# Waits per chunk after transposes, an earlier gelu and diagonals, and unrolled turns for crowded experts in a two-block transformer kernel

**Trace summary.** How to read it: one execution, slowest core, us unless ns; L and a number is a source line. 1 busy time by engine, 2 the same in 40 slices (tenths; PEclk the granted TensorE clock), 3 DMA queues, 4 the chain that set the end, 5 groups by cost and what they waited for, 6 DMA issues and landing times. The chain is left out here.

```text
span 2479.4 us, 27608 instructions
## 1 busy us (share of the span) xinstructions
PE 2220.8 (90%) x9548; PEld 1596.2 (64%) x9549; DVE 1544.9 (62%) x2520; ACT 1064.3 (43%) x1569; POOL 504.2 (20%) x530
## 2 busy tenths in 40 slices
PE   7999998777777677799999989989999999999996
PEld 6998776222222222237689867768888888888885
DVE  5773247565655565432545440558898898888986
ACT  3485013121211112111734321727676776777764
POOL 0000017666666666640000000000000000000000
PEclk9999998989898988899999999989999999999998
DMA  7444529999999999996054544049999999999993
GB/s 293 162 154 153 206 81 365 377 365 371 365 383 344 374 372 369 357 359 229 33 178 154 201 165 140 30 147 315 348 344 344 343 342 356 329 339 351 343 357 110
DMA packets 354913, 678.58 MB, mean 274 GB/s; under 512 B 13504, under 2 KB 221504, under 8 KB 354688
## 3 DMA queue, kind: packets, MB, share of 16 engines
q1 hardware_dynamic: 279008, 401.24, 48.0%
q0 software_dynamic: 75808, 276.07, 29.1%
HBM read 676.21 MB, written 1.05 MB: 273 GB/s over the span
## 5 line engine op out<-in xcount | busy, mean ns | idle before, releaser
L1374 PE MATMUL psum<-weight_ring,region 128*128 128x512 f32 x1024 | 531.5, 653 | 166.5 <-issue 114.1
L2086 DVE TENSOR_TENSOR weights_low<-weight_ring,piece_hi 128x2048 fp32r<-128x2048 f32 (+1 forms) x285 | 588.5, 2109 | 49.4 <-ACT piece_hi L1135 41.9
L1374 PEld LDWEIGHTS psum<-weight_ring,region 128*128 128x128 f32 x1024 | 198.1, 205 | 499.3 <-issue 489.2
L1135 ACT ACTIVATE piece_hi<-weight_ring 128x2048 fp32r<-128x2048 f32 (+1 forms) x285 | 493.6, 1768 | 30.4 <-PE psum L1558 27.8
L1926 DVE CUSTOM_DVE_ANT_0 weight_ring<-weight_ring,psum 128x1024 f32<-128x1024 f32 x224 | 272.7, 1218 | 186.7 <-DMA weight_ring<-in_peer_u,region 136.2
L1545 PE MATMUL psum<-piece_hi,tokens_hi 128*128 128x512 f32 x704 | 285.5, 406 | 4.8 <-DVE weights_low L2086 2.7
L802 POOL DMA_INDIRECT weight_ring<-in_peer_u,region x256 | 251.7, 983 | 154.7 <-issue 70.5
L1546 PE MATMUL psum<-weights_low,tokens_hi 128*128 128x512 f32 x704 | 278.3, 395 | 0.0
L1547 PE MATMUL psum<-piece_hi,tokens_low 128*128 128x512 f32 x704 | 278.2, 395 | 0.0
L810 POOL DMA_INDIRECT weight_ring<-in_peer_v,region x256 | 243.9, 953 | 150.5 <-issue 74.1
L991 ACT ACTIVATE region<-constants,region 128x128 f32<-128x128 f32 x256 | 83.5, 391 | 340.2 <-issue 116.1
(11 more groups left out here) (303 smaller groups left out, 3369.0 us busy)
## 6 DMA issues: line engine op xcount, KB each, us to landing
weight_ring<-in_w_exp_in SPq DMA_DIRECT2D x176, 1024.0 KB, 11.7
weight_ring<-in_w_exp_out SPq DMA_DIRECT2D x48, 1536.0 KB, 7.2
weight_ring<-in_w_in SPq DMA_DIRECT2D x12, 2048.0 KB, 7.8
weight_ring<-in_w_ffn_in SPq DMA_DIRECT2D x22, 1024.0 KB, 6.7
weight_ring<-in_w_exp_out SPq DMA_DIRECT2D x8, 2048.0 KB, 8.8
weight_ring<-in_w_out SPq DMA_DIRECT2D x6, 2048.0 KB, 12.0
weight_ring<-in_w_in_fox SPq DMA_DIRECT2D x5, 2048.0 KB, 7.8
weight_ring<-in_w_ffn_out SPq DMA_DIRECT2D x6, 1536.0 KB, 6.3
```

The source lines that it names most:

```text
L1135: act.activation(dst, src, ACT.Copy).then_inc(e_hi, 1)
L1374: ins = pe.matmul(psum[:, peer_bank(t, half), :], diag[:, k, :], v_row(n)[:, 512 * half:512 * half + 512], start=(s < TILES and k == 0), s ...
L2086: dve.tensor_tensor(low_of(n), piece(n), hi_of(n).bitcast(F32), ALU.subtract).then_inc(e_low, 1)
```

**Starting point.**

| what | value |
|---|---|
| time, median of three runs | 2475.96 us |
| profiled execution: its time, its span | 2481.24 us, 2479.4 us |
| TensorE matmul, busy share of the span | 90% |
| VectorE, ScalarE, GpSimd, busy shares | 62%, 43%, 20% |
| mean granted TensorE clock, share of full speed | 0.953 |
| DMA rate in the four windows of 10 us from 400 us on | 347, 333, 334, 322 GB/s |
| DMA rate in the three windows from 450 us on | 410, 408, 404 GB/s for 450:460, 460:470, 470:480 |

**Reference program.**

```python
# block 1
h = rmsnorm(x, g_mix); proj = h @ w_in          # attention, LRU, memory attention, gates
x = x + merged @ w_out
h2 = rmsnorm(x, g_ffn)
q = h2 @ w_q; sc = q . sub_keys; idx, gate = two-stage top 16 of 128 x 128, 8 heads
x = x + sum over picks of gate * gelu(h2 . u_tab[idx]) * v_tab[idx]
x = rmsnorm(x, g_final)
# block 2, two layers
proj = x @ w_in;  x = layer_norm(ALPHA * x + mix @ w_out)
x = layer_norm(ALPHA * x + ffn(x))              # layer 0: silu(a) * b @ w_out, layer 1: 8 experts, top 2
```

**Change tried.** After a set of transposes, TensorE no longer waits for the last chunk ahead of the first product; inside that product it waits for each chunk ahead of the matmul that reads it. ScalarE does `gelu(0)` ahead of the last four copies of the queries and `diagonals(0)` between them, and takes the square roots of a layer norm ahead of the copy of the memory values. The three turns for crowded experts are written out one by one, and their counts are read into registers ahead of the last expert, in all engines.

```diff
         with eng.Fori(0, NE - 1) as e:
             body(e, e, False)
+        eng.wait_ge(routed, 2)
+        counts = [eng.value_load(over_n[0:1, i:i + 1], min_val=0, max_val=S) for i in range(OVER)]
         body(NE - 1, NE - 1, False)
-        eng.wait_ge(routed, 2)
-        with eng.Fori(0, OVER) as i:
-            n = eng.value_load(over_n[0:1, bass.ds(i, 1)], min_val=0, max_val=S)
-            with eng.If(n > P):
-                body(eng.value_load(over_e[0:1, bass.ds(i, 1)], min_val=0, max_val=NE - 1), i + NE, True)
+        for i in range(OVER):
+            with eng.If(counts[i] > P):
+                body(eng.value_load(over_e[0:1, i:i + 1], min_val=0, max_val=NE - 1), i + NE, True)
             with eng.Else():
                 skip(i + NE)
...
         best_exps(1)
-        queries(12, 15)
         gelu(0)
-        queries(15, 16)
+        queries(12, 14)
+        diagonals(0)
+        queries(14, 16)
         scores(3)
-        diagonals(0)
...
+                root()
                 memory_values(1)
-                root()
                 transposed("x3T")
...
-        def feature_major(name, w, c, src, nk):
+        def feature_major(name, w, c, src, nk, turned=None):
 
             bank = begin(name)
             for k in range(nk):
+                if turned is not None:
+                    wait_freed(pe, (turned, k))
                 ins = pe.matmul(bank[:, 0:S], w[:, k, c * P:(c + 1) * P], src[:, k, :], start=(k == 0), stop=(k == nk - 1))
...
         transposes("hT", work, 2)
-        wait_freed(pe, ("hT", KD - 1))
...
             for k in range(KD):
+                if c == 0:
+                    wait_freed(pe, ("hT", k))
                 pe.matmul(bank, hi[:, k, :], act_hi[:, k, :], start=(k == 0), stop=False)
...
             transposes(("aT", layer), x_tok, 5 + 2 * layer)
-            wait_freed(pe, (("aT", layer), KD - 1))
...
                         for k in range(KD):
+                            if f == 0 and g == 0:
+                                wait_freed(pe, (("aT", 0), k))
```

More of the change, by code:

```diff
@@ L1161, in expert @@
                 return
-            last = isinstance(b, int)
+            last = b == NE - 1 if isinstance(b, int) else False
             for j in LAST:
@@ L1221, in transposes, with token_major @@
                         end(ins, (tag, k))
-        def feature_major(name, w, c, src, nk):
+        def feature_major(name, w, c, src, nk, turned=None):
             bank = begin(name)
             for k in range(nk):
+                if turned is not None:
+                    wait_freed(pe, (turned, k))
                 ins = pe.matmul(bank[:, 0:S], w[:, k, c * P:(c + 1) * P], src[:, k, :], start=(k == 0), stop=(k == nk - 1))
             end(ins, name)
-        def token_major(name, w, t, n0, n, src, nk=KD):
+        def token_major(name, w, t, n0, n, src, nk=KD, turned=None):
             bank = begin(name)
             for k in range(nk):
+                if turned is not None:
+                    wait_freed(pe, (turned, k))
                 ins = pe.matmul(bank[:, 0:n], src[:, k, t * P:(t + 1) * P], w[:, k, n0:n0 + n], start=(k == 0), stop=(k == nk - 1))
@@ L1272, in _ @@
         transposes("memT", work, 1)
-        wait_freed(pe, ("memT", KD - 1))
         w = unit(("mem_kv", 0), KD, 512)
         for c in range(MH):
-            feature_major(("km", c), w, c, actT, KD)
+            feature_major(("km", c), w, c, actT, KD, "memT" if c == 0 else None)
         w = unit(("mem_kv", 1), KD, 512)
@@ L1348, in _ @@
         transposes("h2T", work, 3)
-        wait_freed(pe, ("h2T", KD - 1))
         pe.sem_inc(v_used, USED0)
@@ L1353, in _ @@
             for c in range(4 * g, 4 * g + 4):
-                feature_major(("pq", c), unit(("peer_q", g), KD, 512), c % 4, actT, KD)
+                feature_major(("pq", c), unit(("peer_q", g), KD, 512), c % 4, actT, KD, "h2T" if c == 0 else None)
             wait_freed(pe, ("pq", 4 * g + 3))
@@ L1382, in _ @@
         transposes("x2T", x_tok, 4, [k for k in range(KD) if pl.bank["x2T", k] in of_last_tile])
-        wait_freed(pe, ("x2T", KD - 1))
         for layer in range(2):
             if layer:
-                wait_freed(pe, ("x3T", KD - 1))
                 bank = begin(("forget",))
@@ L1389, in _ @@
                 for k in range(KD):
+                    wait_freed(pe, ("x3T", k))
                     ins = pe.matmul(bank[0:SH, 0:S], wf[:, k, :], actT[:, k, :], start=(k == 0), stop=(k == KD - 1))
@@ L1395, in _ @@
             for c in range(SH // 2 + nk):
-                feature_major(("in2", layer, c), unit(("w_in2", layer, c // 4), KD, 512), c % 4, actT, KD)
+                feature_major(("in2", layer, c), unit(("w_in2", layer, c // 4), KD, 512), c % 4, actT, KD,
+                              "x2T" if layer == 0 and c == 0 else None)
                 if c >= 1 and layer == 0:
@@ L1475, in _ @@
         for t in range(TILES):
-            token_major(("router", t), wr, t, 0, NE, actT)
+            token_major(("router", t), wr, t, 0, NE, actT, turned=("aT", 1) if t == 0 else None)
         pe.wait_ge(masked, 1)
```

**Predicted.** TensorE was taken to bound the stages around most transposes, gathers the product-key layer, VectorE's empty turns the end. Gains 6 + 5 + 4 - 1.5 + 0.5 = 14 us gave 2462 us, range 2453 to 2470.

**Effect.** New time over old: 0.9905, so faster.

The changed kernel takes 2451.73 us (median, 2449.10 to 2452.35) beside 2475.52 us for the kernel before on the same chips: a ratio of 0.9905 with a 95% interval of 0.9887 to 0.9922, 23.8 us faster.

A forecast was written before the change was run, and what follows sets the result against it.

The forecast's parts named there:

- The roots: 0.5 us said: Square roots of the layer norm, taken earlier: claimed to give about 0.5 us.
- The waits per chunk: 6 us said: TensorE's waits for the last copied chunk, 8.4 us in all: most of each goes, counted as 6 us gained.
- The gather layer: 5 us said: Product-key layer, bound by transfers: with `gelu(0)` early, dots go on about 11 us sooner; counted as 5 us gained.
- Its dots, and so the gathers of `u`, stop meanwhile: Product-key layer: VectorE's 11.71 us stand ahead of step 0's weights halts gathers; 7 us of transfer lost.
- The end: 4 us said less 1.5 for the reads: Last sum to final norm: half of VectorE's 8.14 us idle goes, 4 us; reads ahead of last expert cost 1.5 us.
- The strongest way to slower: Three reads each stall every engine 2.7 us, written-out turns save nothing, later waits absorb other gains: 2484 us; slower 0.04.

**Why the prediction was right on the sign and short on the size.**

The 23.8 us come from two things: 12.4 us from the waits per chunk and 10.1 us from taking the roots ahead of the copy of the memory values. Each was measured by making that edit alone in the kernel before. The unrolled turns add 3.0 us, and the earlier gelu and diagonals add nothing: alone they cost 1.9 us.

**The roots: 0.5 us said, 10.1 us measured.** This is the step that failed most: the term of 0.5 us had no row behind it, and the prediction took the move of one call for a detail. In the kernel before, ScalarE did two copies first, of products that TensorE still had 7.07 us to work on, and then loaded the root's table (1.28 us); VectorE waited 8.48 us for the root that stood behind them, and only then could TensorE turn the normed tokens. ScalarE did its instructions in program order, so the 0.2 us root was late by all of what the copies ahead of it waited for. With the root first, the same products cover the norm and TensorE goes on without a gap: 8.8 us in place of 16.8 us from the start of those products to the end of the transposes. Part of that, and 1.7 us in the 16 products behind the transposes (5.32 to 3.62 us), is the clock: TensorE's granted clock was 0.50 after its waits for the norm in the kernel before and 1.00 with the roots moved.

**The waits per chunk: 6 us said, 12.4 us measured.** The mechanism was right, the size half. The waits read from the profile were 8.4 us, and the prediction counted most of them. What it left out is the speed of the products around them, which often ran at the lower of TensorE's two clock levels behind an idle wait. Outside the gather layer, the waits per chunk alone cut TensorE's idle time from 81.9 to 83.9 us (three kernels without them) to 78.0 us, and its busy time on the same matmuls from 1637.2 to 1641.9 us to 1632.1 us: at least as much came from faster products as from shorter waits. The 64 products after the third set of transposes took 15.74 us behind a wait of 1.89 us and 14.05 us without it, so that the place gave 3.6 us. With three of the waits kept but filled with products that nobody reads, these 64 products took 14.05 us too, though they started no earlier, and the kernel was 3.2 us faster. That points to the idle wait as what brings the clock down, but does not prove it for every place: in one kernel the same idle wait was followed by 14.05 us, and ahead of the dense layer the clock had fallen before the wait began, while TensorE waited 3.04 us for the norm. The Trainium skill, "TensorE: Matmul & The Clock Gate", Part 1, "What's actually happening", says that a gate passes all or half of the 2.4 GHz pulses depending on how busy the engine has been; the trace agrees, with granted clocks of 1.00 and 0.50 in these stretches, 2.4 and 1.2 GHz. Not every place gave that much: ahead of the first projections the wait fell from 2.6 to 0.3 us, and 2.8 us appeared two products later, in front of a copy by ScalarE.

**The gather layer: 5 us said, -1.9 us measured.** "Its dots, and so the gathers of `u`, stop meanwhile" was nearly all wrong. VectorE's stand was there, and the early gelu removed it (0.35 us left), but GpSimd kept issuing a gather every 1.25 us during the stand: the ring of 8 `u` rows let it run on ahead of the dots. In the trace that the prediction read, with the longest stand (11.71 us), one gather waited 3.08 us in place of 0.30; in five other kernels with the old order, with stands of 7.1 to 8.7 us, none did. The rate in the 40 us concerned was 347 GB/s without the stand and 353 GB/s with a stand of 7.77 us. The low rate of 334 GB/s in the one trace at hand was put down to the stand, but three of its four windows, with 333, 334 and 322 GB/s from 410 to 440 us, lie almost wholly behind the stand, which ended at 411.94 us. What sets the rate in these windows is not shown, and neither is why the new order costs a little.

**The end: 4 us said less 1.5 for the reads, 3.0 measured.** In sum this held; its two parts were both too large. VectorE's idle stretch went from 8.14 to 4.99 us, not to half, and the reads ahead of the last expert, whose 1.5 us no row supported, cost nothing that can be seen: from the first expert product to VectorE's last sums 801.9 to 803.5 us with them, 802.0 to 803.7 without. The Trainium skill, "Runtime: NRT & Kernel Launch", "Instruction fetch mechanics", says that a taken branch to code that is not loaded has to wait for the fetch, and that unrolling is therefore preferred. The trace shows 1.7 us left for each written-out turn (4.99 / 3), of 2.7 us in the loop; how much of either is reads, branches or fetches was not taken apart, and no run here ties a fetch to them.

**The strongest way to slower** needed the reads to hold up every engine and the other gains to be absorbed. Neither happened: each of the three parts that help gave about as much alone as its share in the whole.

**What to carry to other kernels.**

When a diff moves a call on an in-order engine, look up what stands in front of it in the trace, however cheap the call is: a 0.2 us root was worth 10 us because of the copy ahead of it. Price a wait of TensorE by what follows it as well as by its own length, from the products behind it and their granted clock. And before an idle engine is called the cause of a low transfer rate, look whether the engine that issues the transfers waited for it, and for how long: here it was 3.08 us once, beside a stand of 11.71 us.

**What was not expected of the hardware.**

The same idle wait of 1.89 us was followed by the lower clock in three kernels (15.74 us for the 64 products) and by the full clock in a fourth (14.05 us), with nothing changed in or near that stretch. Filling the wait ahead of the router with six small products brought nothing, and the router's own products started 0.2 to 0.4 us later, while starting the router's products per chunk shortened the same stretch from 28.1 to 29.3 us to 26.7 to 27.7 us; the reason is open.
